# Hybrid diffusion backbone on eight cores: LayerNorm tails handed to the next block, softmax divisors as exp(-ln)

## The chip, the cores and the metric

The kernel runs on the eight cores of one Trainium2 chip, as eight copies of one program on different tokens, with no exchange between them. The metric is device time in microseconds (us) of the slowest core. PE is TensorE, ACT ScalarE, DVE VectorE, POOL GpSimd, SP SyncE.

## The reference

Four layers of a transformer, with x of 16 x 256 context tokens and 8 x 1024 latent tokens of width 1024. A core has two context sequences (512 tokens, "P") and one latent sequence (1024 tokens, "S").

```python
h = x * (1 + scale1) + shift1
q, k, v, p = split(h @ w_in)
attn = attend(q, k, v)                   # 8 query heads, 2 key heads of 64; a sink logit per head
pool = pool_mixer(p)                     # windowed means less the token, a linear map per group
x = LayerNorm(alpha * x + gate1 * (concat(attn, pool) @ w_out))
h = x * (1 + scale2) + shift2
x = LayerNorm(alpha * x + gate2 * ConvFFN(h))   # up, depthwise conv of 3, SwiGLU, down (2816)
```

Context queries see all 256 keys of their sequence. Latent queries see 256 cached keys and the latent keys at a distance of 128 or less. Outputs are x after the last layer and the context's keys and values of every layer.

## The kernel before

The program is a list of operations; each engine runs its own in the order of the list. `Prog.add` (line 67) derives waits from names of buffers: a reader waits for the last writer of a name, a writer for its last readers. A wait is on a count of the other engine's finished operations. TensorE's operations do not wait for each other. All operations are issued at line 166, so tiles tell more than lines.

x is kept transposed in `xT` (8 chunks of 128 channels x 1536 tokens, f32), the modulated input of the next matmuls in `hT` (bf16). Tokens 0 to 511 are P, 512 to 1535 are S; the names `xT0P`, `xT0S`, `hT0S` and so on have one entry per chunk and half, so both 512-token blocks of S share a name. Weights stream through five `ring` buffers by GpSimd's DMA queue. PSUM has eight banks `pb0` to `pb7`, handed out as slots of two.

A layer has these stages:

1. Input projection, rotary and pooling (lines 614 to 762).
2. Attention (lines 766 to 823). A task is a block of 128 queries and one key head (4 query heads, 512 columns): 24 per layer, 8 of context with one group of two key blocks, 16 latent with two or three groups. `att_S` puts the scores of a group in PSUM. `att_PV` takes the exponential on ScalarE (`PT`, 128 x 1024, or 128 x 512 for a single key block) and adds the value matmuls to one of four accumulator banks; the sink matmul opens it. Half of the accumulator's rows hold the sum, half the divisor. After a task's last group VectorE takes the reciprocal of the divisor into `lnm` or `lnq` (line 806) and multiplies it into `hT` (line 807). The list has the scores of group n + 1 ahead of the exponential of group n.
3. `proj_ln` (line 554), output projection and first LayerNorm. For each of three blocks of 512 tokens, eight units: stage `s1` has 8 matmuls, the accumulation into `xT` (SCALAR_TENSOR_TENSOR, DVE), a bf16 copy `ybf` and a square `ysq` (ACT); `s3`, two units later, adds both over channels with a matmul of ones into banks 6 and 7. The rest, `ln_tail` (line 526), follows each block: mean and 1/sqrt(var) in `lnm` and `lnq` (the head), then for each chunk a subtraction and a multiplication (DVE), `hT` and the final `xT` (ACT). Its input matmuls read `hT` chunks 0 to 3 and `poolT`.
4. Feed-forward part in two halves of channels (lines 861 to 929). The second half's down projection is again a `proj_ln` with the second LayerNorm; it reads `mT`. In the last layer each block is transposed on TensorE, copied by ScalarE and stored by SyncE's queue after its tail (lines 581 to 588).

Of the kernel before, what the change touches and what calls it, by code (L numbers as in the profile page):

```python
# [200 lines left out]
def build_program(depth=DEPTH, stop=None):  # L201
# [23 lines left out]
    P = Prog()  # L225
    st = ExitStack()
    with st:
# [81 lines left out]
        def TR(out, in_, ident, reads, writes):  # L309
            P.add('pe', 'transpose', (out, in_, ident), None, reads, writes)  # L310

        def ACT(out, in_, func, reads, writes, bias=None, scale=None):
            kw = {}
            if bias is not None:
                kw['bias'] = bias
            if scale is not None:
                kw['scale'] = scale
            P.add('act', 'activation', (out, in_, func), kw, reads, writes)

        def ACP(out, in_, reads, writes):  # L320
            P.add('act', 'copy', (out, in_), None, reads, writes)
# [16 lines left out]
        def DMA(q, out, in_, reads, writes, key):
            P.add(q, 'dma_start', (), dict(out=out, in_=in_), reads, writes, dma_key=key)
# [64 lines left out]
        def cf(par, kind, cond, c):  # L404
            return coef[:, par, kind, cond, c:c + 1]
# [117 lines left out]
                    if 0 <= n < len(units) and k < len(units[n]) and units[n][k] is not None:  # L523
                        units[n][k]()

        def ln_tail(l, which, last, tb, sb0, sb1):
            par = l % 2
            sgn = 'P' if tb == 0 else 'S'
            cond = 0 if tb == 0 else 1
            c0 = tb * 512  # L530
            xres = ['xT%d%s' % (c, sgn) for c in range(8)]
            ACT(lnm[:], ps[:, sb0, :], AF.Identity, ['pb%d' % sb0], ['lnm'], scale=1.0 / D)
            TT(lnq[:], lnm[:], lnm[:], ALU.mult, ['lnm'], ['lnq'])
            STT(lnq[:], ps[:, sb1, :], 1.0 / D, lnq[:], ALU.mult, ALU.subtract, ['pb%d' % sb1, 'lnq'], ['lnq'])
            TS(lnq[:], lnq[:], EPSP, None, ALU.add, None, ['lnq'], ['lnq'])
            ACT(lnq[:], lnq[:], AF.Ln, ['lnq'], ['lnq'])
            ACT(lnq[:], lnq[:], AF.Exp, ['lnq'], ['lnq'], scale=-0.5)
# [8 lines left out]
            for c in range(8):
                xv = xT[:, c, c0:c0 + 512]
                TT(xv, xv, lnm[:], ALU.subtract, [xres[c], 'lnm'], [xres[c]])
                TT(xv, xv, lnq[:], ALU.mult, [xres[c], 'lnq'], [xres[c]])
                if not last:  # L550
                    ACT(hT[:, c, c0:c0 + 512], xv, AF.Identity, [xres[c]] + cres, ['hT%d%s' % (c, sgn)], bias=cf(cpar, kB, cond, c), scale=cf(cpar, kA, cond, c))
                ACT(xv, xv, AF.Identity, [xres[c], 'vecs'], [xres[c]], bias=vecs[:, bcol + c:bcol + c + 1], scale=vecs[:, gcol + c:gcol + c + 1])

        def proj_ln(l, which, last, lhs_fn, nk, rhs_fn, rres_fn, wres, gkind, gres):
            par = l % 2
            reserved.add(3)
            for tb in range(3):
                sgn = 'P' if tb == 0 else 'S'
                cond = 0 if tb == 0 else 1
                c0 = tb * 512  # L560
                units = []
                for dc in range(8):
                    def s1(dc=dc):
                        s = next_slot()
                        lhs = lhs_fn(dc)
                        for k in range(nk):
                            MM(ps[:, 2 * s, :], lhs[k], rhs_fn(k, c0, c0 + 512), k == 0, k == nk - 1, wres + rres_fn(sgn), ['pb%d' % (2 * s)])
                        xv = xT[:, dc, c0:c0 + 512]
                        STT(xv, ps[:, 2 * s, :], cf(par, gkind, cond, dc), xv, ALU.mult, ALU.add, ['pb%d' % (2 * s), gres, 'xT%d%s' % (dc, sgn)], ['xT%d%s' % (dc, sgn)])
                        b = dc % 2  # L570
                        ACP(ybf[b][:], xv, ['xT%d%s' % (dc, sgn)], ['ybf%d' % b])
                        ACT(ysq[b][:], xv, AF.Square, ['xT%d%s' % (dc, sgn)], ['ysq%d' % b])

                    def s3(dc=dc):
                        b = dc % 2
                        MM(ps[:, 6, :], ones[:], ybf[b][:], dc == 0, dc == 7, ['ones', 'ybf%d' % b], ['pb6'])
                        MM(ps[:, 7, :], ones[:], ysq[b][:], dc == 0, dc == 7, ['ones', 'ysq%d' % b], ['pb7'])
                    units.append([s1, None, s3])
                run_pipeline(units)
                ln_tail(l, which, last, tb, 6, 7)  # L580
                if last:
                    for tbk in range(4 * tb, 4 * tb + 4):
                        b = tbk % 2
                        s = next_slot()
                        for c in range(8):
                            TR(slot_flat(s)[:, c * 128:(c + 1) * 128], xT[:, c, tbk * 128:(tbk + 1) * 128], ident32[:], ['xT%d%s' % (c, sgn), 'ident32'], slot_res(s))
                        ACP(ta[b], slot_flat(s), slot_res(s), ['ta%d' % b])
                        DMA('sp', y_out[tbk * 128:(tbk + 1) * 128, :], ta[b], ['ta%d' % b], ['y_out%d' % b], 'yo%d' % b)
            reserved.discard(3)

        for l in range(depth):
          try:
# [196 lines left out]
            def att_PV(u, n):  # L789
                def f():  # L790
                    sl = 2 + n % 2
                    pti = n % 3
                    kvh = u['kvh']
                    h0 = kvh * 64
                    s0 = 64 - h0
                    q0 = u['q0']
                    accb = u['acc']
                    grp = u['grp']
                    ng = len(grp)
                    ACT(PT[pti][:, 0:ng, :], ps[:, 2 * sl:2 * sl + ng, :], AF.Exp, ['pb%d' % (2 * sl + j) for j in range(ng)], ['PT%d' % pti], scale=SCALE)  # L800
                    if u['first']:
                        MM(ps[:, accb, :], sinkL[kvh][:], sinkhl[:, kvh * 512:(kvh + 1) * 512], True, False, ['sinkL', 'sinkhl'], ['pb%d' % accb])
                    for j, (kap, vap, mi, kres, vres) in enumerate(grp):
                        MM(ps[:, accb, :], vap[:, kvh * 128:(kvh + 1) * 128], PT[pti][:, j, :], False, u['last'] and j == ng - 1, [vres, 'PT%d' % pti], ['pb%d' % accb])
                    if u['last']:
                        P.add('dve', 'reciprocal', (rcp[kvh][h0:h0 + 64, :], ps[s0:s0 + 64, accb, :]), None, ['pb%d' % accb], [rcpn[kvh]])
                        TT(hT[h0:h0 + 64, 0:4, q0:q0 + 128], ps[h0:h0 + 64, accb, :].rearrange("p (a b) -> p a b", a=4),
                           rcp[kvh][h0:h0 + 64, :].rearrange("p (a b) -> p a b", a=4), ALU.mult, ['pb%d' % accb, rcpn[kvh]], u['ores'])
                return f

            for b in range(2):
# [230 lines left out]
```

How the kernel before makes its waits and increments, by code:

```python
        def run_engine(ename, eobj):  # L148
            waited = {}
            for op in byeng.get(ename, []):
                need = {}
                for d in op.deps:
                    key = ('e', d.eng)
                    need[key] = (esem[d.eng], max(need.get(key, (None, 0))[1], d.sig_val))
                for k, v in op.dma_waits.items():
                    key = ('d', k)
                    need[key] = (dsem[k], max(need.get(key, (None, 0))[1], v))
                for key, (s, v) in need.items():
                    if waited.get(key, 0) >= v:
                        continue
                    eobj.wait_ge(s, v)
                    self.n_waits += 1
                    waited[key] = v
                if op.meth is None:
                    continue
                ins = getattr(eobj, op.meth)(*op.args, **op.kw)
                if op.dma_key is not None:
                    ins.then_inc(dsem[op.dma_key], 16)
                elif op.signal:
                    ins.then_inc(esem[op.eng], 1)
```

## Time and profile before

| | us |
|---|---|
| two runs | 3316.80, 3345.58; median 3331.19 |
| profiled execution | 3322.86 |
| span of its slowest core (core 1) | 3321.3 |
| spans of the eight cores | 3291.1 to 3321.3 |
| busy on core 1: PE, DVE, ACT, POOL | 2543.8, 1991.7, 1339.9, 198.5 |

The span is from the first to the last instruction of one core. Busy time is the sum over an engine's instructions. A row of the timeline has start, length, engine, line, operation, tiles and shapes, count, and in brackets the idle time before it and the engine that ended it. A row of the windows has the stretch, its length, the busy time of PE, PEld (weight loads), DVE, ACT and POOL with the count of instructions, the mean granted clock, the share of the DMA engines and GB/s. A group of instructions has count, busy time and mean ns of one, then the idle time ahead of them and its releasers. A granted clock of 1.00 is 2.4 GHz, 0.50 is 1.2 GHz.

### The profile page before, as it was taken

The numbers are of one execution on the slowest core, as the hardware profiler recorded it, in microseconds if no ns is written. First come the engines' busy times: TensorE is split into PE (matmuls) and PEld (weight loads), VectorE is DVE, ScalarE is ACT, GpSimd is POOL, SyncE is SP. The second block draws the span as 40 slices with busy tenths as digits, with TensorE's granted clock in tenths as the row PEclk, the third lists the DMA queues.
The fourth block names the chain that finished last, engine by engine and source line by source line (L and its number), as shares of the span: only waits on it lengthen the run. The fifth ranks groups of instructions, "written<-read, shape, count | busy, mean of one in ns | idle before, by whom it ended". The sixth has DMA issues, their size and how long they took to land.

```text
span 3321.3 us, 35077 instructions; the slowest of 8 cores (3291.1 to 3321.3 us)
## 1 busy us (share of the span) xinstructions
PE 2543.8 (77%) x11553; PEld 1039.2 (31%) x11553; DVE 1991.7 (60%) x2350; ACT 1339.9 (40%) x1765; POOL 198.5 (6%) x234
## 2 busy tenths in 40 slices
PE   3767678897588769899666957889857795888965
PEld 2411234343231124344232123334323122333423
DVE  0378477456558657727556856754645865773654
ACT  1324644124623564404552455321363346441344
POOL 1110001011000001001000000000100000000000
PEclk9878889999785789999887579999878568999977
DMA  9940055564111015646222003645602300423201
GB/s 165 133 63 1 1 77 75 72 83 53 22 25 27 1 26 77 80 59 92 27 36 38 0 0 54 91 60 78 77 2 34 38 0 10 52 34 45 32 26 51
DMA packets 243449, 159.13 MB, mean 48 GB/s; under 512 B 39624, under 2 KB 239816, under 8 KB 243272
## 3 DMA queue, kind: packets, MB, share of 16 engines
q0 software_dynamic: 231264, 139.25, 31.7%
q1 hardware_dynamic: 12008, 17.63, 1.7%
q8 instruction: 98, 1.61, 0.2%
q14 instruction: 79, 0.65, 0.1%
HBM read 287.70 MB, written 8.39 MB: 89 GB/s over the span
## 4 chain that ended last, share of the span: by engine, by line
PE 42%; DVE 31%; issue 12%; ACT 11%; DMA 3%; DVEq 1%; ACTq 0%; SPq 0%; POOLq 0%
PE ps L166 42%; DVE U L166 17%; DVE xT L166 7%; ACT U L166 6%; DVE lnq L166 4%; DVE lnm L166 3%; ACT hT L166 2%; DMA ring<-w_mod 1%; DMA U<-vecpack 1%; ACT lnq L166 1%; ACT ybf L166 1%; DMA U<-x_in 1%; DVEq L161 1%; ACT lnm L166 0%; ACTq L161 0%
## 5 line engine op out<-in xcount | busy, mean ns | idle before, releaser
L166 PE MATMUL ps<-hT,ring 128*128 128x512 bf16 x5472 | 1288.6, 394 | 236.7 <-DVE U L166 95.3
L166 PEld LDWEIGHTS ps<-hT,ring 128*128 128x128 bf16 x5472 | 542.5, 101 | 937.8 <-issue 373.8
L166 DVE SCALAR_TENSOR_TENSOR U<-ps,vecs,U 128x510 f32<-128x510 f32 (+1 forms) x704 | 699.3, 1013 | 103.1 <-ACT U L166 64.3
L166 PE MATMUL ps<-U,ring 128*128 128x512 bf16 x2496 | 622.1, 404 | 50.3 <-ACT U L166 38.6
L166 DVE SCALAR_TENSOR_TENSOR xT<-ps,coef,xT 128x512 f32<-128x512 f32 (+1 forms) x256 | 207.5, 817 | 562.2 <-PE ps L166 534.1
L166 ACT ACTIVATE U<-ps,vecs 128x1024 f32<-128x1024 f32 (+3 forms) x384 | 356.9, 972 | 422.7 <-PE ps L166 422.7
L166 DVE TENSOR_TENSOR U<-U 128x512 bf16<-128x512 f32 (+8 forms) x296 | 274.7, 928 | 266.6 <-ACT U L166 257.5
L166 ACT ACTIVATE U<-U 128x512 f32<-128x512 f32 (+1 forms) x176 | 148.4, 843 | 641.1 <-DVE U L166 641.1
L166 PEld LDWEIGHTS ps<-U,ring 128*128 128x128 bf16 x2496 | 255.3, 103 | 375.8 <-issue 125.8
L166 PE MATMUL ps<-U 128*128 128x512 bf16 (+1 forms) x736 | 330.5, 559 | 11.0 <-ACT U L166 10.8
L166 ACT ACTIVATE U<-ps 128x1024 bf16<-128x1024 f32 (+1 forms) x208 | 191.9, 925 | 219.5 <-PE ps L166 218.7
L166 PE MATMUL ps<-ybf,ones 128*128 128x512 bf16 x192 | 78.8, 410 | 230.8 <-ACT ybf L166 230.8
L166 ACT CAST ybf<-xT 128x512 bf16<-128x512 f32 x192 | 118.0, 615 | 285.4 <-DVE xT L166 283.3
L166 DVE RECIPROCAL lnm<-ps 64x512 f32<-64x512 f32 x48 | 161.2, 3359 | 45.4 <-PE ps L166 44.4
L166 DVE RECIPROCAL lnq<-ps 64x512 f32<-64x512 f32 x48 | 160.8, 3350 | 17.5 <-PE ps L166 16.4
L166 ACT ACTIVATE xT<-xT,vecs 128x512 f32<-128x512 f32 x192 | 156.2, 813 | 30.7 <-DVE xT L166 15.0
L166 DVE TENSOR_TENSOR xT<-xT,lnq 128x512 f32<-128x512 f32 x192 | 132.9, 692 | 45.4 <-ACT lnq L166 27.8
L166 ACT ACTIVATE hT<-xT,coef 128x512 bf16<-128x512 f32 (+1 forms) x184 | 149.3, 819 | 22.8 <-DVE xT L166 18.7
L166 ACT COPY U<-ps 128x512 f32<-128x512 f32 (+1 forms) x88 | 62.0, 744 | 199.4 <-DVE U L166 151.4
L166 PEld LDWEIGHTS ps<-U 128*128 128x128 bf16 (+1 forms) x736 | 50.6, 105 | 290.9 <-issue 290.9
L166 POOL DMA_DIRECT2D ring<-w_up x88 | 77.2, 878 | 1056.6 <-PE ps L166 652.9
L166 DVE TENSOR_TENSOR xT<-xT,lnm 128x512 f32<-128x512 f32 x192 | 131.6, 685 | 0.0
(63 smaller groups left out, 1176.5 us busy)
## 6 DMA issues: line engine op xcount, KB each, us to landing
ring<-w_mod POOLq DMA_DIRECT2D x48, 1024.0 KB, 10.6
ring<-w_up POOLq DMA_DIRECT2D x88, 512.0 KB, 6.1
ring<-w_down POOLq DMA_DIRECT2D x16, 896.0 KB, 11.0
ring<-w_down POOLq DMA_DIRECT2D x8, 1024.0 KB, 9.9
U<-x_in SPq DMA_DIRECT2D x12, 512.0 KB, 4.5
y<-U SPq DMA_DIRECT2D x12, 512.0 KB, 2.7
ring<-w_in POOLq DMA_DIRECT2D x32, 128.0 KB, 3.5
ring<-w_in POOLq DMA_DIRECT2D x4, 1024.0 KB, 12.6
```

Of the source, the lines that this page charges most:

```text
L161: eobj.wait_ge(s, v)
L166: ins = getattr(eobj, op.meth)(*op.args, **op.kw)
```

## The change

Two things change. First, the divisor: VectorE's reciprocal becomes two ScalarE activations, Ln from PSUM and Exp with scale -1. Second, `ln_tail` is cut into nine pieces, a head and eight chunks, and kept in a list `pending`. Each unit of the next block emits one piece after its own `s1` (the first unit two). The last block's pieces are emitted in one go at the end of `proj_ln`. Of the chunks' `hT` writes every second one goes to VectorE (TENSOR_SCALAR). In the last layer the stores of a block follow the next block's units.

```diff
+        pending = []
+
+        def emit_pending(k):
+            for _ in range(min(k, len(pending))):
+                pending.pop(0)()
+
-        def ln_tail(l, which, last, tb, sb0, sb1):
+        def ln_tail_pieces(l, which, last, tb, sb0, sb1):
...
+            def chunk(c):
+                def f():
+                    xv = xT[:, c, c0:c0 + 512]
+                    TT(xv, xv, lnm[:], ALU.subtract, [xres[c], 'lnm'], [xres[c]])
+                    TT(xv, xv, lnq[:], ALU.mult, [xres[c], 'lnq'], [xres[c]])
+                    if not last:
+                        if c % 2 == 0:
+                            ACT(hT[:, c, c0:c0 + 512], xv, AF.Identity, [xres[c]] + cres, ['hT%d%s' % (c, sgn)], bias=cf(cpar, kB, cond, c), scale=cf(cpar, kA, cond, c))
+                        else:
+                            TS(hT[:, c, c0:c0 + 512], xv, cf(cpar, kA, cond, c), cf(cpar, kB, cond, c), ALU.mult, ALU.add, [xres[c]] + cres, ['hT%d%s' % (c, sgn)])
+                    ACT(xv, xv, AF.Identity, [xres[c], 'vecs'], [xres[c]], bias=vecs[:, bcol + c:bcol + c + 1], scale=vecs[:, gcol + c:gcol + c + 1])
+                return f
+            return [head] + [chunk(c) for c in range(8)]
...
                         ACT(ysq[b][:], xv, AF.Square, ['xT%d%s' % (dc, sgn)], ['ysq%d' % b])
+                        emit_pending(2 if dc == 0 else 1)
...
                 run_pipeline(units)
-                ln_tail(l, which, last, tb, 6, 7)
...
+                emit_pending(len(pending))
+                if last and tb > 0:
+                    store_block(tb - 1)
+                pending.extend(ln_tail_pieces(l, which, last, tb, 6, 7))
+            emit_pending(len(pending))
+            if last:
+                store_block(2)
...
-                        P.add('dve', 'reciprocal', (rcp[kvh][h0:h0 + 64, :], ps[s0:s0 + 64, accb, :]), None, ['pb%d' % accb], [rcpn[kvh]])
+                        ACT(rcp[kvh][s0:s0 + 64, :], ps[s0:s0 + 64, accb, :], AF.Ln, ['pb%d' % accb], [rcpn[kvh]])
+                        ACT(rcp[kvh][s0:s0 + 64, :], rcp[kvh][s0:s0 + 64, :], AF.Exp, [rcpn[kvh]], [rcpn[kvh]], scale=-1.0)
```

The order of ScalarE in layer 0's latent attention, before: rows `U<-ps` are the exponentials of the scores.

```order
L166 ACTIVATE U<-ps 128x1024 [waits s_pe,s_act] x2
L166 ACTIVATE U<-ps 128x512 [waits s_pe,s_act]
L166 ACTIVATE U<-ps 128x1024 [waits s_pe,s_act] x2
L166 ACTIVATE U<-ps 128x512 [waits s_pe,s_act]
L166 ACTIVATE U<-ps 128x1024 [waits s_pe,s_act] x2
L166 ACTIVATE U<-ps 128x512 [waits s_pe,s_act]
```

Now, at the same place (`lnm` and `lnq` hold the divisors):

```order
L166 ACTIVATE U<-ps 128x1024
L166 ACTIVATE U<-ps 128x1024 [waits s_pe]
L166 ACTIVATE U<-ps 128x512 [waits s_pe]
L166 ACTIVATE lnq<-ps 64x512 [waits s_pe,s_dve]
L166 ACTIVATE lnq<-lnq 64x512 [waits s_act]
L166 ACTIVATE U<-ps 128x1024
L166 ACTIVATE U<-ps 128x1024 [waits s_pe]
L166 ACTIVATE U<-ps 128x512 [waits s_pe]
L166 ACTIVATE lnm<-ps 64x512 [waits s_pe,s_dve]
```

After each task's last exponential two activations now stand ahead of the next task's first, and the first of them waits for TensorE.

The order of VectorE in layer 0's first LayerNorm, before: the end of block 0's tail, block 1's accumulations and the head of block 1's tail.

```order
L166 TENSOR_TENSOR xT<-xT,lnm 128x512
L166 TENSOR_TENSOR xT<-xT,lnq 128x512 [waits s_dve]
L166 SCALAR_TENSOR_TENSOR xT<-ps,coef,xT 128x512 [waits s_pe] x8
L166 TENSOR_TENSOR lnq<-lnm 128x512 [waits s_act,s_dve]
L166 SCALAR_TENSOR_TENSOR lnq<-ps,lnq 128x512 [waits s_pe,s_dve]
L166 TENSOR_SCALAR lnq<-lnq 128x512 [waits s_dve]
L166 TENSOR_TENSOR xT<-xT,lnm 128x512
L166 TENSOR_TENSOR xT<-xT,lnq 128x512 [waits s_dve,s_act]
```

Now, from block 2's first accumulation, with block 1's tail behind it:

```order
L166 SCALAR_TENSOR_TENSOR xT<-ps,coef,xT 128x512 [waits s_pe]
L166 TENSOR_TENSOR lnq<-lnm 128x512 [waits s_act]
L166 SCALAR_TENSOR_TENSOR lnq<-ps,lnq 128x512 [waits s_dve]
L166 TENSOR_SCALAR lnq<-lnq 128x512 [waits s_dve]
L166 TENSOR_TENSOR xT<-xT,lnm 128x512
L166 TENSOR_TENSOR xT<-xT,lnq 128x512 [waits s_dve,s_act]
L166 SCALAR_TENSOR_TENSOR xT<-ps,coef,xT 128x512 [waits s_pe]
L166 TENSOR_TENSOR xT<-xT,lnm 128x512 [waits s_dve,s_act]
L166 TENSOR_TENSOR xT<-xT,lnq 128x512 [waits s_dve]
L166 TENSOR_SCALAR hT<-xT,coef 128x512 [waits s_dve]
L166 SCALAR_TENSOR_TENSOR xT<-ps,coef,xT 128x512 [waits s_pe]
L166 TENSOR_TENSOR xT<-xT,lnm 128x512 [waits s_dve,s_act]
```

All eight accumulations of a block stood in a row after the former tail; now the tail's multiplications stand between them, and those of block 1's chunks wait for ScalarE.

The order of TensorE at the start of block 2 of the same LayerNorm, before:

```order
L166 MATMUL ps<-hT,ring 128x512 [waits s_act,s_dve]
L166 MATMUL ps<-hT,ring 128x512 x3
L166 MATMUL ps<-U,ring 128x512 x4
L166 MATMUL ps<-hT,ring 128x512 [waits s_dve]
L166 MATMUL ps<-hT,ring 128x512 x3
L166 MATMUL ps<-U,ring 128x512 x4
L166 MATMUL ps<-ybf,ones 128x512 [waits s_act]
L166 MATMUL ps<-ysq,ones 128x512 [waits s_dve,s_act]
L166 MATMUL ps<-hT,ring 128x512 x4
```

Now:

```order
L166 MATMUL ps<-hT,ring 128x512 [waits s_dve]
L166 MATMUL ps<-hT,ring 128x512 x3
L166 MATMUL ps<-U,ring 128x512 x4
L166 MATMUL ps<-hT,ring 128x512 [waits s_act,s_dve]
L166 MATMUL ps<-hT,ring 128x512 x3
L166 MATMUL ps<-U,ring 128x512 x4
L166 MATMUL ps<-ybf,ones 128x512
L166 MATMUL ps<-ysq,ones 128x512 [waits s_dve]
L166 MATMUL ps<-hT,ring 128x512 [waits s_dve]
L166 MATMUL ps<-hT,ring 128x512 x3
L166 MATMUL ps<-U,ring 128x512 x4
L166 MATMUL ps<-ybf,ones 128x512 [waits s_act]
```

The units' first matmuls (of `hT`) waited for the tail at the block's start; now the second unit waits for ScalarE and the third for VectorE, each for a chunk that the unit ahead of it emitted.

## Rows read from the trace of the kernel before

**Rows 1.** Cores: the slowest core's span and mean granted TensorE clock.

```profile
core 1: 3321.3 us, clock 0.846
```

**Rows 2.** Windows, attention of layers 0 to 3 (columns as told above).

```profile
219.90:322.90 103.00, 83.19 (x248) 17.82 (x247) 97.07 (x49) 47.98 (x52) 3.50 (x4) 0.77 0.27 36
1007.60:1122.60 115.00, 106.17 (x248) 18.51 (x247) 97.03 (x48) 47.98 (x52) 0.69 (x1) 0.56 0.04 5
1806.40:1921.10 114.70, 103.09 (x248) 18.55 (x247) 99.21 (x62) 47.98 (x52) 0.00 (x0) 0.59 0.04 5
2604.70:2721.40 116.70, 111.99 (x249) 19.27 (x247) 97.03 (x48) 47.98 (x52) 0.87 (x1) 0.51 0.05 6
```

**Rows 3.** VectorE groups by shape: count, busy us, mean ns, idle before and its releasers.

```profile
L166 DVE SCALAR_TENSOR_TENSOR xT<-ps,coef,xT 128x512 f32<-128x512 f32 x224 | 166.4, 750 | 382.8 <-PE ps L166 354.7 <-ACT ysq L166 26.9 <-ACT xT L166 1.1
...
L166 DVE RECIPROCAL lnm<-ps 64x512 f32<-64x512 f32 x48 | 161.2, 3359 | 45.4 <-PE ps L166 44.4
...
L166 DVE TENSOR_TENSOR xT<-xT,lnq 128x512 f32<-128x512 f32 x192 | 132.9, 692 | 45.4 <-ACT lnq L166 27.8
...
L166 DVE TENSOR_SCALAR lnq<-lnq 128x512 f32<-128x512 f32 x24 | 10.2, 427 | 2.5
```

**Rows 4.** ScalarE groups by shape, same columns.

```profile
L166 ACT ACTIVATE U<-ps 128x1024 bf16<-128x1024 f32 x160 | 163.3, 1023 | 169.7 <-PE ps L166 168.9
L166 ACT ACTIVATE xT<-xT,vecs 128x512 f32<-128x512 f32 x192 | 156.2, 813 | 30.7 <-DVE xT L166 15.0
L166 ACT ACTIVATE hT<-xT,coef 128x512 bf16<-128x512 f32 x176 | 140.2, 800 | 22.8 <-DVE xT L166 18.7 <-DVE coef L166 4.1
...
L166 ACT ACTIVATE ysq<-xT 128x512 bf16<-128x512 f32 x192 | 119.9, 624 | 0.0
...
L166 ACT ACTIVATE lnq<-lnq 128x512 f32<-128x512 f32 x48 | 30.2, 630 | 47.8 <-DVE lnq L166 45.6
...
L166 ACT ACTIVATE U<-ps 128x512 bf16<-128x512 f32 x48 | 28.7, 597 | 49.8 <-PE ps L166 49.8
...
L166 ACT ACT_TABLE_LOAD x10 | 12.8, 1283 | 33.9 <-PE ps L166 14.6 <-DVE U L166 10.5 <-DVE lnq L166 8.8
```

**Rows 5.** Timeline of VectorE, second half of layer 1's attention, two tasks apart.

```profile
1081.33 3.36 DVE L166 RECIPROCAL lnm<-ps 64x512 f32<-64x512 f32 x1 [2.08 <-PE ps L166]
...
1093.36 3.36 DVE L166 RECIPROCAL lnm<-ps 64x512 f32<-64x512 f32 x1 [2.08 <-PE ps L166]
```

**Rows 6.** Timeline, start of layer 0's attention.

```profile
219.92 1.94 ACT L166 ACTIVATE U<-ps 128x1024 bf16<-128x1024 f32 x2 [1.25 <-PE ps L166]
...
222.20 3.36 DVE L166 RECIPROCAL lnm<-ps 64x512 f32<-64x512 f32 x1 [6.02 <-PE ps L166]
```

**Rows 7.** Timeline, layer 0's first LayerNorm and the feed-forward part's start.

```profile
324.67 1.41 DVE L166 SCALAR_TENSOR_TENSOR xT<-ps,coef,xT 128x512 f32<-128x512 f32 x2
...
343.96 0.38 PE L166 MATMUL ps<-ysq,ones 128*128 128x512 bf16 x1 [0.15 <-ACT ysq L166]
...
358.58 1.41 DVE L166 SCALAR_TENSOR_TENSOR xT<-ps,coef,xT 128x512 f32<-128x512 f32 x2
...
395.94 0.75 DVE L166 SCALAR_TENSOR_TENSOR xT<-ps,coef,xT 128x512 f32<-128x512 f32 x1
...
435.08 3.11 DVE L166 SCALAR_TENSOR_TENSOR U<-ps,vecs,U 128x510 f32<-128x510 f32 x4 [4.07 <-ACT U L166]
```

**Rows 8.** Timeline of TensorE in layer 0's second LayerNorm.

```profile
819.14 3.61 PE L166 MATMUL ps<-U,ring 128*128 128x512 bf16 x16
...
838.87 0.58 PE L166 MATMUL ps<-ybf,ones 128*128 128x512 bf16 x1 [16.11 <-ACT ybf L166]
...
843.11 1.89 PE L166 MATMUL ps<-U,ring 128*128 128x512 bf16 x8
...
875.90 3.62 PE L166 MATMUL ps<-U,ring 128*128 128x512 bf16 x8
...
910.71 5.21 PE L166 MATMUL ps<-ring,hT 128*128 128x128 bf16 x64 [8.34 <-ACT hT L166]
```

More of the change, by code:

```diff
@@ L531, in ln_tail @@
             xres = ['xT%d%s' % (c, sgn) for c in range(8)]
[L532 to L537, printed above, removed]
             if which == 1:
@@ L545, in ln_tail, with head @@
                 cres = ['cfA1_%d' % cpar, 'cfB1_%d' % cpar]
[L546 to L552, printed above, removed]
+            def head():
+                ACT(lnm[:], ps[:, sb0, :], AF.Identity, ['pb%d' % sb0], ['lnm'], scale=1.0 / D)
+                TT(lnq[:], lnm[:], lnm[:], ALU.mult, ['lnm'], ['lnq'])
+                STT(lnq[:], ps[:, sb1, :], 1.0 / D, lnq[:], ALU.mult, ALU.subtract, ['pb%d' % sb1, 'lnq'], ['lnq'])
+                TS(lnq[:], lnq[:], EPSP, None, ALU.add, None, ['lnq'], ['lnq'])
+                ACT(lnq[:], lnq[:], AF.Ln, ['lnq'], ['lnq'])
+                ACT(lnq[:], lnq[:], AF.Exp, ['lnq'], ['lnq'], scale=-0.5)
@@ new lines, in ln_tail_pieces, with store_block @@
+            return [head] + [chunk(c) for c in range(8)]
+        def store_block(tb):
+            sgn = 'P' if tb == 0 else 'S'
+            for tbk in range(4 * tb, 4 * tb + 4):
+                b = tbk % 2
+                s = next_slot()
+                for c in range(8):
+                    TR(slot_flat(s)[:, c * 128:(c + 1) * 128], xT[:, c, tbk * 128:(tbk + 1) * 128], ident32[:], ['xT%d%s' % (c, sgn), 'ident32'], slot_res(s))
+                ACP(ta[b], slot_flat(s), slot_res(s), ['ta%d' % b])
+                DMA('sp', y_out[tbk * 128:(tbk + 1) * 128, :], ta[b], ['ta%d' % b], ['y_out%d' % b], 'yo%d' % b)
@@ L562, in proj_ln, with s1 @@
                 for dc in range(8):
-                    def s1(dc=dc):
+                    def s1(dc=dc, sgn=sgn, cond=cond, c0=c0):
                         s = next_slot()
@@ L579, in proj_ln @@
                 run_pipeline(units)
-                ln_tail(l, which, last, tb, 6, 7)
[L581 to L588, printed above, removed]
+                emit_pending(len(pending))
[5 more added lines that the diff above has]
+                store_block(2)
             reserved.discard(3)
@@ L805, in f @@
                     if u['last']:
-                        P.add('dve', 'reciprocal', (rcp[kvh][h0:h0 + 64, :], ps[s0:s0 + 64, accb, :]), None, ['pb%d' % accb], [rcpn[kvh]])
+                        ACT(rcp[kvh][s0:s0 + 64, :], ps[s0:s0 + 64, accb, :], AF.Ln, ['pb%d' % accb], [rcpn[kvh]])
+                        ACT(rcp[kvh][s0:s0 + 64, :], rcp[kvh][s0:s0 + 64, :], AF.Exp, [rcpn[kvh]], [rcpn[kvh]], scale=-1.0)
                         TT(hT[h0:h0 + 64, 0:4, q0:q0 + 128], ps[h0:h0 + 64, accb, :].rearrange("p (a b) -> p a b", a=4),
-                           rcp[kvh][h0:h0 + 64, :].rearrange("p (a b) -> p a b", a=4), ALU.mult, ['pb%d' % accb, rcpn[kvh]], u['ores'])
+                           rcp[kvh][s0:s0 + 64, :].rearrange("p (a b) -> p a b", a=4), ALU.mult, ['pb%d' % accb, rcpn[kvh]], u['ores'])
                 return f
```

## The prediction

> **What bounds the kernel now.** I began with the list of cores: the slowest core spans 3321.3 us at a mean granted clock of 0.846 [rows 1]. The profiled execution took 3322.86 us, 1.6 us more than that span, and the sum below is made against 3322.86; the two other runs have a median of 3331.19, 0.25% above.
>
> The change touches two stages of every layer. The first is attention. A table of four windows gives it from the first exponential of the scores to the last normalisation: 103.0, 115.0, 114.7 and 116.7 us, together 449.4 [rows 2]. VectorE is busy for 97 to 99 us of each. That is the 24 reciprocals of a layer at 3.36 us plus 24 multiplies at about 0.69 [rows 3], so a task (one query block and one key head) costs VectorE 4.18 us with gaps. In layer 0 that is the bound: 24 times 4.18 is 100. In layers 1 to 3 it is not. There the granted clock is 0.56, 0.59 and 0.51, and TensorE is busy 103 to 112 us [rows 2]: 24 tasks fill it at 1.2 GHz. In the second half of layer 1 two tasks with three key groups last 12.03 us from reciprocal to reciprocal, 6.02 each, and before each reciprocal VectorE waited for TensorE [rows 5]. So the reciprocal that the change removes is hidden behind TensorE in the second half of three of four layers.
>
> The second is the projection with its LayerNorm, in three blocks of 512 tokens. In layer 0 the blocks begin at 324.67, 358.58 and 395.94, and the feed-forward part's first VectorE work is at 435.08 [rows 7]. Of some 36 us per block the tail takes about half: 16 multiplies of 0.69 on VectorE, 16 activations of 0.80 to 0.81 on ScalarE [rows 3, 4]. TensorE stands still meanwhile (16.11 us in one block of layer 0's second LayerNorm) and restarts at half clock: 8 matmuls take 3.62 us there, against 1.89 at full clock [rows 8].
>
> **Part 1: reciprocal to ScalarE.** VectorE loses 96 times 3.36 us. ScalarE gains, per task, Ln from PSUM (0.60, as its other 512-column reads of PSUM) and Exp (0.63) [rows 4]. Neither was seen on 64 partitions; 0.60 and 0.63 bound both, and with the gap a pair costs 1.35. ScalarE has the room: it is busy 48.0 us of each attention stage [rows 2]. But the order matters. Ln stands behind the task's last exponential, waits for the value matmuls that read it, and the next task's exponential is queued behind Ln. Before, TensorE's value matmuls and ScalarE's next exponential ran side by side.
>
> A context task, at half clock: the exponential 1.02; from its end to the accumulator being ready 1.26 (219.92 plus 1.02 to 222.20 [rows 6]); Ln and Exp 1.35 with hand-overs: 3.66. Eight of them: 29.3.
>
> A latent task with three key groups: TensorE needs 6.02 as before [rows 5]. New is a wait. From the issue of the last value matmul to the next task's first one stand 0.28 to drain, 1.38 for Ln and Exp, 1.02 for the next exponential and 0.14, together 2.8. TensorE has 1.7 us of other work to put there (three score or mask matmuls and the sink matmul at 0.43). It waits 1.0: 7.0 per task, 12 tasks, 84. The four tasks with two groups have 10 matmuls for 13: 4.6 plus 1.0, 22.4 in all. A layer: 135.7, four layers 543, against 449.4: plus 93.
>
> This takes half clock throughout. In the trace of before the clock did rise in the middle of layer 0's attention, which has 0.77 on average. I allow seven of the 48 long tasks at full clock (4.9 rather than 7.0), minus 15, and leave **plus 80**. Bounds: plus 95 with no rise, minus 43 with full clock throughout (first rival).
>
> **Part 2: the tail deferred, first LayerNorm (four of them).** I redo layer 0 with its own times. Block 0 is unchanged up to its last statistics matmul, which ends at 344.3 [rows 7]. Block 1's first unit follows at once (1.89 [rows 8]), its accumulation step (0.75) at 346.1. Behind it VectorE stands in order: mean, variance, then a wait for Ln and Exp. From that step to the next: 0.75, then CAST and Square (1.15), mean (0.60), three VectorE steps (1.9), Ln and Exp (1.35), one multiply (0.69), hand-overs 0.8: 7.2 us. Then each unit costs 2.45 on both engines (VectorE 0.75, two of 0.69, and the new TENSOR_SCALAR on every second; ScalarE 0.62, 0.62, 0.81 and half of 0.80). The new TENSOR_SCALAR writes bf16 with pointer scalars; no row has that. Bounds 0.43 and 0.75 [rows 3]; I take 0.43, the same operation. The eighth accumulation is at 346.1 + 7.2 + 6 times 2.45 = 368.0; its CAST, Square and statistics matmuls add 2.7, and 1 goes to half clock after the head. So block 2 may begin at 372, where before it began at about 394 (395.94 less 1.9): 22 us gained so far.
>
> Block 2 gives it back. Blocks 1 and 2 carry the same names: the tail of block 1 writes hT0S to hT7S, and block 2's matmuls read hT0S to hT3S. Its second unit waits for chunk 0, the third for chunk 1, and so on to the fifth, as the waits in the order show. The chain per unit is 8 matmuls (3.62: TensorE idles about 4 us per unit, so I take half clock, as after the waits in [rows 8]), accumulation 0.75, CAST and Square 1.15 (the multiplies wait for Square, since xT too is named by the half), two multiplies 1.39, hT 0.80 or 0.43, hand-overs 0.6: 8.3 or 7.9. First unit, head and the first hT chunk end at 382 (372 + 2.0 + 7.2 + 0.9), four such units at 414.3, three more at 4.2 (CAST, Square, multiplies and two activations in a ring, no hT wait) at 427. Then the last tail, which has no block to hide in: head 5.7, the other chunks 11.5 (seven of 1.39, four of 0.43): 444.2. Before, the last hT chunk came at 433.5 (435.08 less an activation of xT and one of the feed-forward part, 1.6 [rows 7]). **Plus 10.7 each, 43 in all.** With full clock in the four units it would be 7 less each.
>
> **Second LayerNorm (three, and the last).** Here block 2 reads mT, so no hT wait; the xT wait remains. In layer 0 block 1 starts at 819.14 [rows 8]. First unit 2.0, head with the table load 8.4 (1.28 more [rows 4]), six steps of 2.45 and the 3.7 that follow, block 2's first unit and head 9.3, seven units at 4.3, last tail 17.2: hT is ready at 904.5 to 905.2. Before, the next layer's matmul waited for it until 910.71 [rows 8]. I take minus 5.3, three times, minus 16. In the last layer each block's four copies and four stores move behind the next block's units, on SyncE's queue behind nothing else; the same count without hT gives minus 6. **Minus 22.**
>
> **Sum.** 80 + 43 - 22 = 101; 3322.9 + 101 = **3424 us**.
>
> **Rivals.** (1) Full clock in attention. A long task then costs 2.64 of exponentials, 0.62 for the value matmul, 1.35, gaps 0.3: 4.9; a layer 8 times 3.2, 12 times 4.9, 4 times 4.3, about 102, four 406, minus 43. Total minus 22: 3301, within 2%. For it: layer 0's 0.77. Against it: TensorE was busy 112 of 116.7 us in layer 3 and kept 0.51 [rows 2]; the change makes it wait more. It decides at a mean clock above about 0.75 there. The Trainium skill ("TensorE: Matmul & The Clock Gate", Part 1) says that the default state is throttled and that activity releases it. By that rule alone layer 3 should have been at full clock; the trace disagrees with its 0.51, so the rule gets this rival's chance and no more.
>
> (2) The waits in block 2 do not bite, and it runs at block 1's pace. LayerNorm 1 saves 27.9 more each, LayerNorm 2 13, the last 10: minus 140 for all LayerNorms. With part 1 at plus 80: 3263, within 2%; with rival 1 as well: 3140, faster. It decides if block 2's second unit starts within 1 us of the first. Against it: the waits stand in the order.
>
> (3) Ln and Exp of the scores need different tables: 192 loads at 1.28 us, plus 246: 3670. Against it: 10 loads in the whole span [rows 4], though LayerNorm's Ln and attention's Exp already take turns.
>
> **How the numbers follow.** The forecast has 0.60; rival 1 0.24; rival 2 alone 0.05, with rival 1 0.06; rival 3 0.02; 0.03 for smaller shifts that end within 2%. About 2% is what a measurement of this kernel can tell. The forecast's own range is 3385 to 3465 (clock in attention plus 95 or less rise, half or full clock in block 2, 0.75 for the TENSOR_SCALAR). Eight in ten needs rival 1 at its upper part too: 3305 to 3465. Slower 0.62, faster 0.06, same 0.32.
>
> **What would show it.** Right: attention at about 130 us per layer with a granted clock near 0.5; ScalarE idle before Ln on TensorE, TensorE idle before value matmuls on ScalarE for about 1 us; block 1 some 15 us shorter, block 2 of the first LayerNorm longer, with TensorE waiting four times for hT; 10 table loads. Wrong: attention near 100 us, block 2 as fast as block 1, or 200 table loads.

## The result and the profile after

The changed kernel takes 3454.5 us (median), 1.039 [1.036, 1.042] times the kernel before: slower. Medians are over all runs and ratios over undisturbed ones, and in the profiled executions of e1, e2 and e9 cores 0 to 3 had a granted clock 0.02 to 0.03 below that of the others and spans 27 to 28 us longer, so that the experiments below are told by their ratios. The profiled execution took 3455.82 us, against 3322.86 before: plus 133.0.

A table of stages says where. Attention goes from the first exponential of the scores to the end of the last normalisation; the first LayerNorm (LN1) from VectorE's first accumulation to its first feed-forward work; the second (LN2) from the first accumulation to the next layer's first exponential, or in the last layer to ScalarE's last copy. Each cell is the sum of four layers, read from the timeline of the slowest core. For the kernel before this gives 446.5 us of attention, where the windows of [rows 2] sum to 449.4: the third of them reaches 2.7 us past the last normalisation, into the LayerNorm.

| kernel | profiled run | ratio to before, 95% interval | attention | LN1 | LN2 |
|---|---|---|---|---|---|
| before | 3322.9 | 1 | 446.5 | 442.3 | 752.8 |
| after | 3455.8 | 1.0391 [1.0363, 1.042] | 539.1 | 495.0 | 737.8 |
| e1 divisor alone | 3436.9 | 1.0253 [1.0236, 1.027] | 540.7 | 438.2 | 763.2 |
| e2 tails alone | 3373.5 | 1.0113 [1.0077, 1.015] | 433.7 | 500.2 | 744.4 |
| e3 after, names by block | 3296.6 | 0.9951 [0.992, 0.9983] | 539.9 | 384.2 | 693.2 |
| e4 after, divisor later | 3311.4 | 0.9994 [0.9981, 1.0006] | 404.4 | 489.0 | 740.6 |
| e7 after, hT names alone | 3389.0 | 1.0202 [1.0163, 1.0241] | 539.6 | 430.6 | 739.2 |
| e8 after, hT on ScalarE | 3463.1 | 1.0421 [1.0357, 1.0485] | 540.5 | 501.0 | 743.2 |
| e9 before, divisor late | 3294.6 | 0.9899 [0.987, 0.9929] | 399.1 | 441.1 | 757.4 |
| e5b e2 with names by block | 3187.3 | 0.9593 [0.9571, 0.9615] | 420.1 | 388.0 | 693.2 |
| e6b both mends | 3191.8 | 0.9621 [0.9596, 0.9647] | 439.1 | 378.2 | 693.6 |
| e10 e6 with hT on ScalarE | 3177.3 | 0.9551 [0.9529, 0.9572] | 414.3 | 385.5 | 699.2 |

The cores of one execution differ by the clock that they were granted in attention, and the slowest is often one where attention took longest. Over the eight cores of one execution the sum of attention ranges from 418.0 to 446.5 us before (mean 434.0), from 538.4 to 540.9 after (539.6), from 537.5 to 540.7 in e1 (538.3), from 387.2 to 403.6 in e9 (396.2), from 410.9 to 432.5 in e5b (417.5), from 401.2 to 439.1 in e6b (421.6) and from 383.6 to 414.3 in e10 (395.7). Differences of attention by the table carry that choice of core.

Of the 133.0 us, attention has 92.6 (539.1 less 446.5), LN1 52.7, LN2 minus 15.0. The other 2.7 lie outside the change: the feed-forward parts are 2.4 us shorter, and attention of layer 0 began at 225.0 us where it had begun at 219.9, and on the slowest cores of the kernels here, in which nothing ahead of that differs, it began anywhere from 219.4 to 226.2.

The slowest core, for [rows 1], and the four windows of attention, for [rows 2]:

```profile
core 7: 3454.2 us, clock 0.836
```

```profile
225.00:359.10 134.10, 106.19 (x238) 17.96 (x238) 16.51 (x24) 74.34 (x100) 5.13 (x6) 0.54 0.21 28
1053.40:1188.50 135.10, 108.52 (x239) 18.18 (x239) 16.54 (x25) 74.35 (x100) 0.00 (x0) 0.51 0.03 4
1883.90:2018.10 134.20, 106.96 (x238) 17.95 (x238) 16.47 (x24) 74.34 (x100) 0.00 (x0) 0.53 0.03 4
2715.30:2851.00 135.70, 109.44 (x238) 18.13 (x238) 16.51 (x24) 74.31 (x100) 0.87 (x1) 0.50 0.03 5
```

VectorE's busy time fell from 97 to 16.5 us, as the change meant; ScalarE's rose from 48.0 to 74.3, little over half of the window. No engine is full, and the stage is 19 to 31 us longer. So it is a chain of waits, and the groups by shape say between whom (count, busy us, mean ns, then idle time ahead and its releasers), for [rows 3, 4]:

```profile
L166 PE MATMUL ps<-U 128*128 128x512 bf16 x368 | 188.9, 602 | 108.0 <-ACT U L166 108.0
...
L166 DVE TENSOR_TENSOR xT<-xT,lnm 128x512 f32<-128x512 f32 x192 | 131.6, 685 | 96.3 <-ACT ysq L166 96.3
...
L166 DVE TENSOR_SCALAR hT<-xT,coef 128x512 bf16<-128x512 f32 x84 | 45.8, 546 | 9.1
...
L166 ACT ACTIVATE lnq<-lnq 64x512 f32<-64x512 f32 x48 | 30.3, 631 | 4.9 <-ACT lnq L166 0.7
...
L166 ACT ACTIVATE lnm<-ps 64x512 f32<-64x512 f32 x48 | 28.4, 592 | 84.7 <-PE ps L166 84.7
...
L166 ACT ACT_TABLE_LOAD x10 | 12.8, 1283 | 33.3 <-PE ps L166 14.0 <-DVE U L166 10.5 <-DVE lnq L166 8.8
```

The first row is the value matmuls: 108.0 us of waiting for ScalarE's exponentials, where the trace of before had 5.5 in this group:

```profile
L166 PE MATMUL ps<-U 128*128 128x512 bf16 x368 | 174.2, 559 | 5.5 <-ACT U L166 5.3
```

Over 96 tasks the 108.0 are 1.13 us each. The Ln row shows the other half of the ring: ScalarE waited 84.7 us for TensorE ahead of 48 of the 96 Ln. The timeline of one task in layer 1, for [rows 5] (rows of three engines, in order of time):

```profile
1098.90 0.59 ACT L166 ACTIVATE lnm<-ps 64x512 f32<-64x512 f32 x1 [1.93 <-PE ps L166]
...
1099.58 0.63 ACT L166 ACTIVATE lnm<-lnm 64x512 f32<-64x512 f32 x1
1100.23 1.94 ACT L166 ACTIVATE U<-ps 128x1024 bf16<-128x1024 f32 x2
1100.38 0.68 DVE L166 TENSOR_TENSOR hT<-ps,lnm 64x512 bf16<-64x512 f32 x1 [6.27 <-ACT lnm L166]
...
1101.40 1.01 PE L166 MATMUL ps<-U 128*128 128x512 bf16 x2 [1.26 <-ACT U L166]
...
1114.45 0.68 DVE L166 TENSOR_TENSOR hT<-ps,lnm 64x512 bf16<-64x512 f32 x1 [6.27 <-ACT lnm L166]
```

ScalarE stands 1.93 us before Ln, does Ln and Exp, and only then the next exponential at 1100.23; TensorE waits 1.26 for that. Two tasks take 14.07 us (1114.45 less 1100.38), 7.04 each, against 6.02 in [rows 5].

LN1 of layer 0, for [rows 7]: its first accumulation is at 360.95, and block 2 begins with the first row. The two rows `lnm<-ps` are the heads of block 1's and of block 2's tail, 52.5 us apart.

```profile
407.50 1.55 PE L166 MATMUL ps<-hT,ring 128*128 128x512 bf16 x4
...
410.87 0.75 DVE L166 SCALAR_TENSOR_TENSOR xT<-ps,coef,xT 128x512 f32<-128x512 f32 x1 [3.33 <-PE ps L166]
...
412.82 0.58 ACT L166 ACTIVATE lnm<-ps 128x512 f32<-128x512 f32 x1
...
418.98 1.86 PE L166 MATMUL ps<-hT,ring 128*128 128x512 bf16 x4 [8.22 <-ACT hT L166]
...
427.04 1.86 PE L166 MATMUL ps<-hT,ring 128*128 128x512 bf16 x4 [3.63 <-DVE hT L166]
...
435.46 1.86 PE L166 MATMUL ps<-hT,ring 128*128 128x512 bf16 x4 [4.00 <-ACT hT L166]
...
443.41 1.86 PE L166 MATMUL ps<-hT,ring 128*128 128x512 bf16 x4 [4.11 <-DVE hT L166]
...
457.39 0.38 PE L166 MATMUL ps<-ybf,ones 128*128 128x512 bf16 x1 [1.56 <-ACT ybf L166]
...
463.93 0.55 DVE L166 TENSOR_SCALAR hT<-xT,coef 128x512 bf16<-128x512 f32 x1
...
465.29 0.57 ACT L166 ACTIVATE lnm<-ps 128x512 f32<-128x512 f32 x1
...
482.09 0.55 DVE L166 TENSOR_SCALAR hT<-xT,coef 128x512 bf16<-128x512 f32 x1
...
484.31 3.11 DVE L166 SCALAR_TENSOR_TENSOR U<-ps,vecs,U 128x510 f32<-128x510 f32 x4 [1.68 <-ACT U L166]
```

Units 2 to 5 start 8.06, 8.42 and 7.95 us apart, each after a wait for the chunk of hT that the unit ahead of it wrote for block 1. LN2 of layer 0, for [rows 8], where block 2 reads mT and has no such wait:

```profile
867.99 3.61 PE L166 MATMUL ps<-U,ring 128*128 128x512 bf16 x16
...
898.17 3.62 PE L166 MATMUL ps<-U,ring 128*128 128x512 bf16 x16
...
956.81 3.47 PE L166 MATMUL ps<-ring,hT 128*128 128x128 bf16 x31 [14.61 <-DVE hT L166]
```

Blocks 1 and 2 begin at the first two rows, the next layer's matmul of hT at the third: 88.8 us after block 1, where [rows 8] had 91.6 (910.71 less 819.14).

### The profile page after: what moved, and what is told of

Same layout as the page of the kernel before. It is cut to its first block, busy times and chain, and to the rows that moved or that the text cites. A ratio compares the mean times of both kernels' runs of the same rounds, so it can differ in the third digit from the quotient of the medians.

```text
span 3454.2 us, 35099 instructions; the slowest of 8 cores (3436.3 to 3454.2 us)
## 1 busy us (share of the span) xinstructions
PE 2626.8 (76%) x11553; PEld 1047.9 (30%) x11553; DVE 1715.3 (50%) x2338; ACT 1386.5 (40%) x1873; POOL 198.7 (6%) x234
## 4 chain that ended last, share of the span: by engine, by line
PE 39%; DVE 26%; ACT 18%; issue 13%; DMA 4%; DVEq 1%; ACTq 0%; SPq 0%; POOLq 0%
PE ps L166 39%; DVE U L166 16%; ACT U L166 9%; DVE xT L166 7%; ACT lnq L166 3%; ACT lnm L166 2%; ACT ysq L166 2%; DVE lnq L166 1%; DMA ring<-w_mod 1%; DMA U<-vecpack 1%; DVE hT L166 1%; ACT hT L166 1%; ACT ybf L166 1%; DMA U<-x_in 1%; DVEq L161 1%
## 5 line engine op out<-in xcount | busy, mean ns | idle before, releaser
L166 PE MATMUL ps<-hT,ring 128*128 128x512 bf16 x5472 | 1304.8, 398 | 269.0 <-DVE U L166 95.3
L166 PE MATMUL ps<-U,ring 128*128 128x512 bf16 x2496 | 640.5, 412 | 47.0 <-ACT U L166 36.9
L166 PE MATMUL ps<-U 128*128 128x512 bf16 (+1 forms) x736 | 363.8, 605 | 113.4 <-ACT U L166 113.4
L166 ACT ACTIVATE U<-ps 128x1024 bf16<-128x1024 f32 (+1 forms) x208 | 184.3, 917 | 68.9 <-PE ps L166 67.7
L166 DVE TENSOR_TENSOR hT<-ps,lnm 64x512 bf16<-64x512 f32 x48 | 32.8, 682 | 251.3 <-ACT lnm L166 251.3
L166 DVE TENSOR_TENSOR hT<-ps,lnq 64x512 bf16<-64x512 f32 x48 | 33.3, 694 | 236.7 <-ACT lnq L166 224.7
L166 ACT ACTIVATE ysq<-xT 128x512 bf16<-128x512 f32 x192 | 120.2, 626 | 0.0
```

Source lines behind the costliest of these rows:

```text
L166: ins = getattr(eobj, op.meth)(*op.args, **op.kw)
```

## The experiments

Two theories were tried. Attention: the loss comes from the order, Ln and Exp standing in ScalarE's queue ahead of the next exponential; rival, from the work that ScalarE took over. LN1: the loss comes from names that blocks 1 and 2 share; rivals, half clock, the last tail, or two full engines.

**The two parts apart: e1 and e2.** The kernel before with the first part of the diff alone, and the changed kernel with the reciprocal put back:

```diff
-                        ACT(rcp[kvh][s0:s0 + 64, :], ps[s0:s0 + 64, accb, :], AF.Ln, ['pb%d' % accb], [rcpn[kvh]])
-                        ACT(rcp[kvh][s0:s0 + 64, :], rcp[kvh][s0:s0 + 64, :], AF.Exp, [rcpn[kvh]], [rcpn[kvh]], scale=-1.0)
+                        P.add('dve', 'reciprocal', (rcp[kvh][h0:h0 + 64, :], ps[s0:s0 + 64, accb, :]), None, ['pb%d' % accb], [rcpn[kvh]])
```

> The kernel before with the divisor by Ln and Exp alone; LayerNorm tails as before. Theory (the two activations stand in ScalarE's queue between a task's last exponential and the next task's first, and the first of them waits for the value matmuls): attention goes from some 112 to 135 us in each layer, as in the changed kernel, 3318 + 93 = 3411 us, with TensorE idle about 1.1 us per task before its value matmuls. Rival (the two parts cost only together, for instance because the deferred tails leave the clock lower when attention starts): attention stays below 120 us per layer, 3318 to 3350 us.

> The changed kernel with VectorE's reciprocal back: the deferred tails alone. Theory (the tail of block 1 stalls block 2 of the first LayerNorm through names that both blocks share): 53 us lost in four first LayerNorms, 15 won in the second ones, 3318 + 38 = 3356 us, attention at its former 103 to 117 us. Rival (deferral gains by itself, and lost only beside the new divisors, which hold lnm and lnq): 3290 us or less.

Both parts lose by themselves, 2.5% and 1.1%, together 3.7% of the 3.9%. e1 has the changed kernel's attention (540.7) beside the old LayerNorms, e2 the old attention beside a LN1 of 500.2. (e1's LN2 of 763.2 is of core 2; cores 4 to 7 of the same execution have 750.8 to 755.8, the figure of before.) Neither rival holds.

**Names by block: e3, and e7 for hT alone.** In the changed kernel `xT0S` becomes `xT0S1` and `xT0S2`, and so on for xT and hT; who touches both blocks names both. e7 splits hT only.

```diff
+def by_block(names):
+    out = []
+    for r in names:
...
+            out += [r + '1', r + '2']
...
-            sgn = 'P' if tb == 0 else 'S'
+            sgn = ('P', 'S1', 'S2')[tb]
```

> The changed kernel with one name per 512-token block for xT and hT of the latent half, so that block 2's matmuls and accumulations no longer wait for block 1's tail; the same instructions in the same order on each engine, with fewer waits. Theory (names): block 2 takes block 1's 30 us from head to head, where it took 52 in the first LayerNorm and 37 in the second; four times 22 and four times 7, 3454 - 115 = 3340 us. Rival (half clock after the head, the last tail that no block hides, or ScalarE and VectorE being full): block 2 stays above 45 us in the first LayerNorm, 3430 us or more.

> The changed kernel with block names for hT alone; xT keeps one name for both latent blocks. Theory (in the first LayerNorm the wait of block 2's matmuls for hT costs most, the ring of xT the rest): block 2 falls from 52 us from head to head to the 37 of the second LayerNorm, which has the xT wait alone: four times 15, 3451 - 62 = 3390 us, second LayerNorms unchanged. Rival (the accumulations' wait for xT alone sets the pace, and hT's runs beside it): 3435 us or more.

e3 takes LN1 from 495.0 to 384.2 and LN2 from 737.8 to 693.2, and the time to 0.995 of the kernel before though attention is still at 539.9. The same instructions in the same order, with fewer waits, are worth some 4% (1.0391 to 0.9951). That was more than expected: from head to head block 2 takes 25 us and not block 1's 30. The two heads (`lnm<-ps`) and TensorE's units 4 to 8 in block 2 of layer 0's LN1 there:

```profile
411.20 0.58 ACT L180 ACTIVATE lnm<-ps 128x512 f32<-128x512 f32 x1
...
419.53 1.91 PE L180 MATMUL ps<-hT,ring 128*128 128x512 bf16 x4
...
423.20 1.03 PE L180 MATMUL ps<-hT,ring 128*128 128x512 bf16 x4
...
425.44 1.02 PE L180 MATMUL ps<-hT,ring 128*128 128x512 bf16 x4
...
428.15 1.02 PE L180 MATMUL ps<-hT,ring 128*128 128x512 bf16 x4
...
431.11 1.02 PE L180 MATMUL ps<-hT,ring 128*128 128x512 bf16 x4
...
436.71 0.57 ACT L180 ACTIVATE lnm<-ps 128x512 f32<-128x512 f32 x1
```

No unit waits for hT. From the fifth (423.20) on they start 2.2 to 3.0 us apart and run at full clock (1.03 for four matmuls where the rows of after have 1.86): without the waits these units also run at full clock. e7 was expected at 3390 and came to 3389: hT's names carry 64 us of LN1 (495.0 to 430.6), xT's the other 46, and LN2 (739.2) does not feel hT's at all. So the rival (xT alone sets the pace) falls too.

**The divisor one group later: e4 on the changed kernel, e9 on the kernel before.** Ln, Exp and the multiplication of a task are put on the list behind the next group's exponential:

```diff
                     ACT(PT[pti][:, 0:ng, :], ps[:, 2 * sl:2 * sl + ng, :], AF.Exp, ['pb%d' % (2 * sl + j) for j in range(ng)], ['PT%d' % pti], scale=SCALE)
+                    while divq:
+                        divq.pop(0)()
...
                     if u['last']:
+                        def divide():
...
+                        if n == len(aunits) - 1:
+                            divide()
+                        else:
+                            divq.append(divide)
```

> The changed kernel with a task's Ln, Exp and multiplication put behind the next group's exponential instead of ahead of it: the same instructions, another order. Theory (order): the value matmuls are over when ScalarE comes to Ln, and the next exponential is not held up; long tasks go back to TensorE's 6.0 us at half clock, attention to 103 to 115 us per layer, 3454 less 80 to 125: 3360 us. Rival (what costs is the time of Ln and Exp on ScalarE, or a multiplication that reads across partitions): attention stays at 130 us or more, 3430 us or more.

> The kernel before with the divisor by Ln and Exp placed behind the next group's exponential, LayerNorm tails as before: the first part of the change in the other order, by itself. Theory (in that order the divisor is hidden, and attention is bound by TensorE at the clock that it is granted): a layer takes 97 to 110 us where the reciprocal gave 103 to 117, 10 to 42 us less in all, 3276 to 3308 us. Rival (VectorE's reciprocal was hidden by TensorE in three of four layers, so that nothing is to be had): 3310 us or more.

e4 wins back the whole loss of attention and more: 404.4, with the same 297 us of ScalarE work and the same multiplications across partitions. The groups of e4, and below its four windows:

```profile
L166 PE MATMUL ps<-U 128*128 128x512 bf16 x368 | 167.9, 540 | 32.6 <-ACT U L166 32.6
...
L166 ACT ACTIVATE lnm<-ps 64x512 f32<-64x512 f32 x48 | 28.4, 592 | 2.4 <-PE ps L166 1.4
```

```profile
221.40:317.90 96.50, 83.58 (x244) 16.93 (x244) 16.54 (x24) 73.99 (x100) 5.14 (x6) 0.75 0.28 39
1011.80:1121.60 109.80, 108.36 (x241) 18.36 (x241) 16.54 (x25) 75.01 (x100) 0.00 (x0) 0.51 0.04 5
1818.10:1917.30 99.20, 90.77 (x242) 17.35 (x242) 16.53 (x24) 74.33 (x100) 0.88 (x1) 0.66 0.04 6
2608.60:2707.50 98.90, 89.13 (x245) 17.26 (x245) 16.53 (x24) 74.22 (x100) 0.87 (x1) 0.69 0.05 6
```

Ln's wait is gone (84.7 to 2.4 us), and at half clock a layer takes 109.8 with TensorE busy 108.4 of it: now TensorE is the bound. Three layers are shorter still, since the clock rose there, which the expected figure (3360) did not count on. e9 shows that the idea by itself pays, if little: 0.990 [0.987, 0.993] of the kernel before, with 47 us less attention on the slowest core and 38 less by the mean of the eight. Its rival, that nothing is to be had, falls.

**Both mends: e6, with e5 (reciprocal back) beside it; each was run twice.**

> The changed kernel with both mends: block names for xT and hT, and the divisor's activations behind the next group's exponential. If the two losses are separate, their repairs add: 3451 - 149 (names) - 135 (late divisor) = 3167 us, 4.6% below the kernel before. Rival (the late divisor's higher clock in attention or the shorter LayerNorms take from each other): 3220 us or more.

> The kernel with both mends once more, beside its variants on one chip: 3170 to 3190 us. Theory: 10 to 40 us below the same kernel with the reciprocal (attention 97 to 110 us per layer against 103 to 117). Rival: the two are equal, since attention stays at half clock.

> Deferred tails with block names for xT and hT, and VectorE's reciprocal back: the second part of the change without its stall. From the stages of the earlier runs: first LayerNorms 96 for 110.5 us, second ones 195 for 208, the last 108 for 128, attention as before: 3318 - 58 - 59 = 3200 us. Rival (the gain of the block names hangs on VectorE being free of reciprocals before the LayerNorm, or on the clock that attention leaves): 3270 us or more.

> The kernel of deferred tails, block names and VectorE's reciprocal once more, for an interval, which one undisturbed run did not give. By its stages in that run 3197 us, 0.964 of the kernel before; the rival of its first run (3270 us or more) would be 0.986.

e6 came to 0.9575 [0.9516, 0.9634] (3180 to 3194 us for the expected 3167) and again 0.9621 [0.9596, 0.9647]: it beats both kernels, by 4% and by over 7%. e5's first run gave one time that can be compared, 3197.2 us, and no ratio; the second gave 0.9593 [0.9571, 0.9615]. So the repairs nearly add, but on top of the mended tails the late divisor gains nothing over the reciprocal: here theory fell and rival held. The windows of attention in layer 1 of e6b and of e5b tell how:

```profile
985.90:1095.60 109.70, 108.54 (x241) 18.36 (x241) 16.48 (x24) 75.03 (x100) 0.00 (x0) 0.51 0.04 5
```

```profile
991.60:1094.10 102.50, 81.09 (x248) 17.54 (x247) 97.03 (x48) 47.84 (x52) 0.00 (x0) 0.80 0.04 6
```

With the late divisor all four layers of the slowest core stayed at 0.50 or 0.51 and 109.8 us; with the reciprocal three of four were granted 0.77 to 0.80 and ended at VectorE's bound of 102.5 to 102.9. By the mean of the eight cores attention is 421.6 and 417.5: no gain either.

**The rebalancing: e8 on the changed kernel, e10 on e6.** All hT writes go back to ScalarE:

```diff
-                        if c % 2 == 0:
-                            ACT(hT[:, c, c0:c0 + 512], xv, AF.Identity, [xres[c]] + cres, ['hT%d%s' % (c, sgn)], bias=cf(cpar, kB, cond, c), scale=cf(cpar, kA, cond, c))
-                        else:
-                            TS(hT[:, c, c0:c0 + 512], xv, cf(cpar, kA, cond, c), cf(cpar, kB, cond, c), ALU.mult, ALU.add, [xres[c]] + cres, ['hT%d%s' % (c, sgn)])
+                        ACT(hT[:, c, c0:c0 + 512], xv, AF.Identity, [xres[c]] + cres, ['hT%d%s' % (c, sgn)], bias=cf(cpar, kB, cond, c), scale=cf(cpar, kA, cond, c))
```

> The changed kernel with all hT writes on ScalarE, as before the change: the rebalancing part alone undone. Theory (the tail's chain and not an engine's sum of work sets the pace; the VectorE operation took 0.55 us where ScalarE's takes 0.80): 0 to 2 us per LayerNorm, 3445 to 3470 us. Rival (without the rebalancing ScalarE's 2.9 us per unit bound the block): 5 us or more per LayerNorm, 3490 us or more.

> The kernel with both mends and all hT writes on ScalarE: the rebalancing undone where no wait hides it. Theory (in a block with the tail inside, VectorE and ScalarE are both near full, 2.4 and 2.85 us of each unit): 0.1 to 0.4 us per unit in 16 units of 7 LayerNorms and 1.5 us in each last tail, 20 to 55 us more than with the rebalancing. Rival (the chain sets the pace, not ScalarE's sum): under 15 us.

In the stages that it touches the rebalancing is worth 11.4 us in the changed kernel (LN1 6.0, LN2 5.4) and 12.9 in the mended one (7.3 and 5.6): the theory for e8 and the rival for e10. By time e8 can't be told from the changed kernel (the intervals overlap), and e10 is the fastest of all, 0.9551, because its attention took 414.3 where e6b's took 439.1, with the same attention code. The windows of layer 3, e6b and then e10:

```profile
2518.40:2628.20 109.80, 108.64 (x241) 18.37 (x241) 16.49 (x24) 75.07 (x100) 0.19 (x1) 0.51 0.04 5
```

```profile
2511.90:2608.50 96.60, 82.22 (x244) 16.78 (x244) 16.52 (x24) 73.95 (x100) 0.88 (x1) 0.76 0.05 6
```

This is not the scatter of one core: layer 3's attention took 109.8 us on all eight cores in both runs of e6, and 96.6 or 96.7 on all eight of e10. Why the clock rose there is open, and the reciprocal with all hT writes on ScalarE was not run, so that e10 does not show the late divisor to be the better one.

## Why the prediction was right

The forecast was slower, 3424 us; it came to 3454.5, inside the range. By terms, each against the profiled execution of before:

| term | forecast | measured |
|---|---|---|
| attention | +80 | +92.6 |
| LN1, four | +43 | +52.7 |
| LN2, three and the last | -22 | -15.0 |
| outside the change | 0 | +2.7 |
| sum | +101 | +133.0 |

All three terms erred to the low side, and the sum is 32 us short. The upper end of the range, 3465, is also wider than the terms that it names: no rise (95), half clock in block 2 (already in the sum) and 0.75 for the TENSOR_SCALAR (0.32 more in six operations of each LN1 and four of each of three LN2, by my estimate 12 us in all) give about 3451. The measured 3454.5 lies just above that, so that some of the hit is the width of the range.

**Attention: the mechanism and the price right, the allowance wrong.** 135.7 us per layer at half clock were forecast and 134.1 to 135.7 measured; a long task 7.0 and 7.04; the new wait 1.0 and 1.13. Small slips offset each other here: 2.8 less 1.7 is a wait of 1.1 and not 1.0, the four shorter tasks of layer 1 took 20.7 us for 22.4, and the 543 were held against 449.4 where the stage had 446.5. Ln took 0.59 and Exp 0.63 on 64 partitions, as their neighbours on 128 did, and the table loads stayed at 10 (rival 3). The step that failed is the minus 15 for seven tasks at full clock: the granted clock was 0.50 to 0.54 in all four layers, the stage's sum of 539.1 lies only 4 below the 543 of no rise, and rival 1 (3301) with its mean clock above 0.75 did not come near. The runs show that it was the order: with the activations one group later, the same work took 399 to 439 us (e4, e9, e6b, e10), and at the same half clock a layer took 109.8 for 135.

Beside rival 1 stood the Trainium skill's rule ("TensorE: Matmul & The Clock Gate", Part 1) that activity releases the throttle. In layer 1 of e6b TensorE was busy 108.5 of 109.7 us and kept 0.51, which speaks against the rule taken alone; in e5b it was busy 81.1 of 102.5 us and was granted 0.80. The busy time is partly a result of the clock, since the same matmuls take longer at half clock.

**LN1: right mechanism, undersized by 2.5 us each.** Followed in layer 0, from each start (360.95 now): block 2 was to begin at plus 47.3 and began at 46.6. Its first unit, the head and the first chunk were put at 10.1 us and took 11.5 (407.50 to 418.98): I took the unit's 2.0 at full clock, but the clock fell within it (1.55 us for its first four matmuls, 1.91 for the next four), and it took 3.4 to the accumulation at 410.87. The four stalled units, forecast 8.3 and 7.9, came 8.0 to 8.4 apart, the later ones 4.2 to 4.5 (the matmuls of ybf are at 453.19, 457.39 and 461.84). The last tail was put at 17.2 and took 18.2 (464.48, where the TENSOR_SCALAR at 463.93 ends, to 482.64): its TENSOR_SCALAR takes 0.55 and not the 0.43 that I chose between 0.43 and 0.75. The mean over four layers is 13.2 for 10.7. Rival 2, that the waits do not bite, asked for block 2's second unit within 1 us of the first, and there 8.22 us of waiting stand. One reading was off without entering the sum: before, block 2's matmuls began at 392.23, at half clock, and not at the 394 that I took. What e3 adds is the price of the names: 155 us for all LayerNorms (495.0 + 737.8 less 384.2 + 693.2). Against the kernel before, rival 2 had put LayerNorms without these waits at minus 140; they came to minus 118 in e3 and minus 114 in e5b.

**LN2: right sign, gain too large.** Minus 1.5, 0.9 and 2.9 for the 5.3 forecast, and minus 9.7 for minus 6 in the last layer. In layer 0, 867.99 to 898.17 are 30.2 us for 28.8, and the last tail took 18.5 for 17.2: the same undersized tail, where the head waits on ScalarE behind the last chunk's xT. The units of block 2 kept to the 4.3.

## What to carry to other kernels

Moving work to an idle engine is priced by its place in that engine's queue, before its duration: the same two activations cost 93 us ahead of the next exponential and gained 47 one group later (104 and 38 by the mean of the eight cores, e1 and e9). When a tail is deferred into the next block, each buffer name that both blocks share becomes a wait per unit, so split the names by block first; that was the difference between 1.1% slower and 4.1% faster. In these LayerNorms a stall of TensorE was paid twice, once as idle time and again as half clock after it (four matmuls took 1.86 us behind waits of 3.6 to 8.2 us and 1.03 without them); in attention the clock did not follow the waits in that way (e6b and e5b).

## What was unexpected of the hardware

The granted clock in attention could not be foretold from the trace of before. The late divisor's attention, one code, took 109.8 us per layer at 0.50 to 0.51 in all four layers of e6b, 96.5 to 109.8 at 0.51 to 0.75 in e4 and 95.4 to 105.3 at 0.55 to 0.76 in e9. Over four layers that is 40 us, more than all that the late divisor was to gain over the reciprocal. Part of it repeats from core to core, as layer 3 of e6b and e10 does, which points to what runs ahead of attention. The runs do not say how: e6b and e10 differ only in where the LayerNorms around it write hT, and have 439.1 and 414.3 (421.6 and 395.7 by the mean of the eight cores).

A multiplication that reads its factor from other partitions costs nothing here: the hT multiplications with lnm and lnq took 682 and 694 ns, where both operands on their former partitions gave 683 and 694 before the change.
